# 128 bytes of gap between the five parts of the low weights in SBUF, on a two-stack transformer kernel

## The chip, the cores and the metric

The kernel runs on one core of a Trainium2 chip. The metric is device microseconds of one execution; lower is better. Before the change the median of three runs was 2239.13 us (2238.23 to 2242.41).

## The reference, cut to what matters

Two stacks of layers run one after the other on 256 tokens of width 1024, in float32. The first stack has two layers of differential attention, a state-space mixer, gated linear attention, a gated feed-forward network (FFN, width 2816) and a gated projection. The second has four layers of stick-breaking, block or sliding-window attention and the same kind of FFN, each modulated by a vector that comes from `ada_w_2`. Nearly all of the work is `tokens @ weights`:

```python
proj = a @ w_in[i]
h = h + mix @ w_out[i]
h = h + (silu(f @ w_ffn_gate[i]) * (f @ w_ffn_up[i])) @ w_ffn_down[i]
lam = exp(sum(lq1 * lk1)) - exp(sum(lq2 * lk2)) + lambda_init
```

The last line matters only because its four small inputs are the array `lam_in` of the kernel.

## The kernel before

**The split product.** TensorE multiplies in a reduced float32 format (F32R), so each large product is made of three: weights and activations are each the sum of a high part (the value rounded to F32R) and a low part (the rest), and the kernel adds high x high, high x low and low x high. The helper `three` issues them, always in this order, as three matmuls of 256 columns, each with its own weight load (lines 718, 719 and 720):

```python
pe.matmul(dst, w_hi[:, w, cols], hi, start=start, stop=False, skip_group_check=True)
pe.matmul(dst, w_hi[:, w, cols], lo, start=False, stop=False, skip_group_check=True)
return pe.matmul(dst, w_lo[:, w, cols], hi, start=False, stop=stop, skip_group_check=True)
```

The same products stand in another order in lines 787, 788 and 791 (the first query and key of a layer). Lines 869 to 871 and 1059 to 1061 use two neighbouring parts of `w_hi` and `w_lo` at once as the moving operand, for values that are wanted by token.

**Where the weights come from.** SyncE's queue loads blocks of 128 x 1024 weights (512 KB) into the eleven slots of `wslot`. ScalarE makes the high part of a slot (line 1389, `w_hi<-wslot`). VectorE makes the low part, in `low` and `low_of` (lines 1931 and 1922) and in two more places (lines 1937 and 1973), and so frees the slot:

```python
dve.tensor_tensor(w_lo[:, part, :], wslot[:, n, :], w_hi[:, part, :], ALU.subtract).then_inc(slot_used[n], 1)
```

`w_hi` and `w_lo` hold five parts each, as rows of 1024 floats (4096 bytes) in each partition. In an FFN, parts 0 to 3 take the gate and up blocks of two steps in turn, and part 4 the down block. `w_lo` is declared right behind `w_hi`, so a low part lies 20,480 bytes behind its high part. `h_hi`, `h_lo`, `mid_hi`, `mid_lo`, `y_hi` and `y_lo` are the split activations, the moving operand of the three matmuls.

**The order.** The engines' programs are written out by hand, phase by phase, with semaphores between them; FFN steps run in loops of two steps, and in five of the six FFNs each loop pass also makes a piece of the modulation vector on VectorE and ScalarE and turns it with four small TensorE transposes (line 728, `bank<-const,ysq`).

**The small array that moves.** `lam_in` (2048 bytes in each partition) gets the four lambda vectors by four loads of the setup (line 568) and is read once, in line 2419, into `lam_tmp`. `z_sb` has the same size; its first use of its own is in the state-space mixer (line 1650).

Of the kernel before, what the change touches and what calls it, by code (L numbers as in the profile page):

```python
# [21 lines left out]
F32R = mybir.dt.float32r  # L22
# [6 lines left out]
P = 128  # L29
D = 1024  # L30
# [5 lines left out]
DEPTH = 2  # L36
# [82 lines left out]
PART_DOWN = 4  # L119
# [140 lines left out]
def two_stacks(nc, a, table_dram, cols, out):  # L260
    phases = schedule()
    ctx = ExitStack()
    with ctx:
        ctx.enter_context(nc.allow_non_contiguous_dma(reason="small parameters"))

        def sb(name, shape, dt=F32):
            return ctx.enter_context(nc.sbuf_tensor(name, shape, dt))
# [20 lines left out]
        z_sb = sb("z_sb", [P, 2, S])  # L288
# [14 lines left out]
        cum = sb("cum", [P, 8])  # L303
        wend = sb("wend", [P, 4])
        w_hi = sb("w_hi", [P, PART_DOWN + 1, D], F32R)
        w_lo = sb("w_lo", [P, PART_DOWN + 1, D], F32R)
        const = sb("const", [P, table_dram.shape[1]])
        ada_bias = pcol[:, 2:4, :].rearrange("p n c -> p (n c)")
        lam_in = sb("lam_in", [P, DEPTH, 4, 64])
        lam_tmp = sb("lam_tmp", [P, DEPTH, 2, 64])  # L310
        lam = sb("lam", [P, DEPTH, 4])
        neg_lam = sb("neg_lam", [P, DEPTH])
# [2232 lines left out]
```

## Time and profile before

| what | value |
|---|---|
| median of three runs | 2239.13 us (2238.23 to 2242.41) |
| the profiled execution's own time | 2245.8 us |
| its span (first to last instruction) | 2244.0 us |
| TensorE, matmuls (PE) | 2139.9 us busy, 95% of the span |
| TensorE, weight loads (PEld, beside the matmuls) | 2032.7 us, 91% |
| VectorE (DVE) | 1565.3 us, 70% |
| ScalarE (ACT) | 1161.0 us, 52% |
| mean granted TensorE clock | 0.986 of full speed |

Matmuls overlap in the records: the end of each is modelled, and the next one starts before it. What a matmul costs in a dense run is therefore the time from one start to the next, not its length.

### The profile page before, as it was taken

The numbers are of one execution on the slowest core, as the hardware profiler recorded it, in microseconds if no ns is written. First come the engines' busy times: TensorE is split into PE (matmuls) and PEld (weight loads), VectorE is DVE, ScalarE is ACT, GpSimd is POOL, SyncE is SP. The second block draws the span as 40 slices with busy tenths as digits, with TensorE's granted clock in tenths as the row PEclk, the third lists the DMA queues.
The fourth block names the chain that finished last, engine by engine and source line by source line (L and its number), as shares of the span: only waits on it lengthen the run. The fifth ranks groups of instructions, "written<-read, shape, count | busy, mean of one in ns | idle before, by whom it ended". The sixth has DMA issues, their size and how long they took to land.

```text
span 2244.0 us, 44682 instructions
## 1 busy us (share of the span) xinstructions
PE 2139.9 (95%) x17278; PEld 2032.7 (91%) x17278; DVE 1565.3 (70%) x2508; ACT 1161.0 (52%) x2163; POOL 0.2 (0%) x4
## 2 busy tenths in 40 slices
PE   7899999999999999998999999999898999998999
PEld 6788899987889999897999887999787999898999
DVE  6586788756857887666887666788677885665554
ACT  4455554545455455565454545455465545665443
POOL 0000000000000000000000000000000000000000
PEclk9999999999999999999999999999999999999999
DMA  5554599845445998543999443899434996543665
GB/s 151 133 155 142 167 306 307 253 114 130 135 132 190 311 305 247 150 128 96 309 307 283 130 141 105 274 307 303 109 104 147 312 307 200 153 119 101 187 181 149
DMA packets 546489, 436.49 MB, mean 195 GB/s; under 512 B 27680, under 2 KB 472264, under 8 KB 546248
## 3 DMA queue, kind: packets, MB, share of 16 engines
q1 hardware_dynamic: 545208, 433.16, 63.8%
q8 instruction: 78, 1.28, 0.2%
q10 hardware_dynamic: 1168, 1.77, 0.2%
q14 instruction: 35, 0.29, 0.0%
HBM read 433.82 MB, written 1.05 MB: 194 GB/s over the span
## 4 chain that ended last, share of the span: by engine, by line
PE 82%; DVE 8%; ACT 5%; issue 1%; DMA 1%; DVEq 1%; SPq 1%; ACTq 0%
PE bank L718 13%; PE bank L719 13%; PE bank L720 13%; PE acc L718 8%; PE acc L719 7%; PE acc L720 7%; PE bank L936 2%; PE bank L1258 2%; ACT w_hi L1389 1%; DVE w_lo L1931 1%; PE bank L946 1%; PE bank L787 1%; PE bank L788 1%; PE bank L791 1%; PE bank L728 1%
## 5 line engine op out<-in xcount | busy, mean ns | idle before, releaser
L1389 ACT ACTIVATE w_hi<-wslot 128x1024 fp32r<-128x1024 f32 x606 | 628.0, 1055 | 504.3 <-PE acc L720 218.8
L718 PE MATMUL bank<-h_hi,w_hi 128*128 128x256 f32 x2784 | 791.6, 284 | 16.3 <-DVE w_lo L1922 7.6
L720 PE MATMUL bank<-h_hi,w_lo 128*128 128x256 f32 x2784 | 777.6, 279 | 0.0
L719 PE MATMUL bank<-h_lo,w_hi 128*128 128x256 f32 x2784 | 777.6, 279 | 0.0
L1931 DVE TENSOR_TENSOR w_lo<-wslot,w_hi 128x1024 fp32r<-128x1024 f32 x412 | 493.1, 1220 | 193.6 <-ACT w_hi L1389 193.1
L718 PEld LDWEIGHTS bank<-h_hi,w_hi 128*128 128x128 f32 x2784 | 529.9, 190 | 31.6 <-DVE w_lo L1922 13.4
L719 PEld LDWEIGHTS bank<-h_lo,w_hi 128*128 128x128 f32 x2784 | 524.5, 188 | 2.2 <-issue 1.7
L720 PEld LDWEIGHTS bank<-h_hi,w_lo 128*128 128x128 f32 x2784 | 523.9, 188 | 0.0
L718 PE MATMUL acc<-mid_hi,w_hi 128*128 128x256 f32 x1120 | 319.4, 285 | 7.3 <-DVE mid_lo L2467 4.0
L719 PE MATMUL acc<-mid_lo,w_hi 128*128 128x256 f32 x1120 | 313.8, 280 | 0.0
L720 PE MATMUL acc<-mid_hi,w_lo 128*128 128x256 f32 x1120 | 313.8, 280 | 0.0
L1881 DVE SCALAR_TENSOR_TENSOR head_work<-wslot,c_act,head_work 128x512 f32<-128x512 f32 x288 | 216.4, 751 | 26.0 <-issue 4.3
L718 PEld LDWEIGHTS acc<-mid_hi,w_hi 128*128 128x128 f32 x1120 | 214.1, 191 | 10.2 <-DVE w_lo L1931 4.5
L719 PEld LDWEIGHTS acc<-mid_lo,w_hi 128*128 128x128 f32 x1120 | 211.3, 189 | 0.0
L720 PEld LDWEIGHTS acc<-mid_hi,w_lo 128*128 128x128 f32 x1120 | 211.0, 188 | 0.0
L1922 DVE TENSOR_TENSOR w_lo<-wslot,w_hi 128x1024 fp32r<-128x1024 f32 x114 | 136.5, 1219 | 15.2 <-ACT w_hi L1389 14.4
L718 PE MATMUL acc<-y_hi,w_hi 128*128 128x256 f32 x384 | 120.2, 313 | 9.6 <-DVE y_lo L2277 3.9
L719 PE MATMUL acc<-y_lo,w_hi 128*128 128x256 f32 x384 | 111.6, 291 | 0.0
L720 PE MATMUL acc<-y_hi,w_lo 128*128 128x256 f32 x384 | 111.5, 290 | 0.0
L2464 DVE TENSOR_TENSOR mid<-silu_g,bank 128x256 f32<-128x256 f32 x132 | 54.7, 415 | 66.8 <-ACT silu_g L1814 66.8
L718 PEld LDWEIGHTS acc<-y_hi,w_hi 128*128 128x128 f32 x384 | 77.5, 202 | 20.4 <-issue 14.0
L1814 ACT ACTIVATE silu_g<-bank 128x256 f32<-128x256 f32 x132 | 48.9, 370 | 89.5 <-PE bank L720 70.2
(293 smaller groups left out, 3030.4 us busy)
## 6 DMA issues: line engine op xcount, KB each, us to landing
wslot<-in_ada_w_dram SPq DMA_DIRECT2D x192, 512.0 KB, 5.9
wslot<-in_ffn_w_gate_dram SPq DMA_DIRECT2D x88, 512.0 KB, 4.9
wslot<-in_ffn_w_up_dram SPq DMA_DIRECT2D x88, 512.0 KB, 5.5
wslot<-in_ffn_w_down_dram SPq DMA_DIRECT2D x88, 512.0 KB, 4.1
wslot<-in_w_in_dram SPq DMA_DIRECT2D x72, 512.0 KB, 5.3
wslot<-in_sb_w_in_dram SPq DMA_DIRECT2D x48, 512.0 KB, 5.0
wslot<-in_w_ffn_gate_dram SPq DMA_DIRECT2D x44, 512.0 KB, 5.0
wslot<-in_w_ffn_up_dram SPq DMA_DIRECT2D x44, 512.0 KB, 5.5
```

What stands on the lines that cost most here:

```text
L718: pe.matmul(dst, w_hi[:, w, cols], hi, start=start, stop=False, skip_group_check=True)
L719: pe.matmul(dst, w_hi[:, w, cols], lo, start=False, stop=False, skip_group_check=True)
L720: return pe.matmul(dst, w_lo[:, w, cols], hi, start=False, stop=stop, skip_group_check=True)
L728: mm = pe.transpose(B(3, P * m, P * m + P), ada_rows[:, P * m:P * m + P], ident)
L936: mm = pe.matmul(B(2 + t, 384, 512), hT[:, k, P * t:P * t + P], wk(2, k), start=(k == 0), stop=(k == KT - 1))
L1258: mm = pe.matmul(B(0, 0, 256), C("ones"), sqT[:, k, :], start=(k == 0), stop=(k == KT - 1))
L1389: return act.activation(dst, src, ACT.Copy)
L1814: act.activation(silu_g[:, b, :], B(b, 0, 256), ACT.Silu).then_inc(sem["silu_ready"], 1)
L1881: return dve.scalar_tensor_tensor(out=out, in0=x, scalar=scalar, in1=y, op0=op0, op1=op1)
L1922: dve.tensor_tensor(w_lo[:, part, :], wslot[:, n, :], w_hi[:, part, :], ALU.subtract)\
L1931: dve.tensor_tensor(w_lo[:, part, :], wslot[:, n, :], w_hi[:, part, :], ALU.subtract).then_inc(slot_used[n], 1)
L2464: dve.tensor_tensor(mid[:, b, :], silu_g[:, b, :], B(b, 256, 512), ALU.mult).then_inc(sem["mid"], 1)
```

## The change

Each part of `w_lo` gets a row of 4096 + 128 bytes, of which the kernel uses the first 4096; `w_hi` keeps its rows of 4096. The array grows from 20,480 to 21,120 bytes in each partition. To have room, `lam_in` is no longer an array of its own but a view of `z_sb`. By the order of declaration, `const` then starts 640 bytes later, and what stands behind it 1,408 bytes earlier.

```diff
         w_hi = sb("w_hi", [P, PART_DOWN + 1, D], F32R)
-        w_lo = sb("w_lo", [P, PART_DOWN + 1, D], F32R)
+        w_lo = sb("w_lo", [P, PART_DOWN + 1, D + 32], F32R)[:, :, 0:D]
         const = sb("const", [P, table_dram.shape[1]])
         ada_bias = pcol[:, 2:4, :].rearrange("p n c -> p (n c)")
-        lam_in = sb("lam_in", [P, DEPTH, 4, 64])
+        lam_in = z_sb[:, :, :].rearrange("p l (n c) -> p l n c", n=4)
```

No instruction is added, removed or moved. On VectorE, in the setup, the row that reads the lambda vectors has another source:

```order
@@ -26,5 +26,5 @@
 L2415 COPY pcol<-bank 128x80
 L2415 COPY pcol<-bank 128x96 x2
-L2419 TENSOR_TENSOR lam_tmp<-lam_in 128x256
+L2419 TENSOR_TENSOR lam_tmp<-z_sb 128x256
 L2421 TENSOR_REDUCE lam<-lam_tmp 128x2x2
 L1881 SCALAR_TENSOR_TENSOR head_work<-ysq,head_work 128x512 x3
```

It stands where it stood. On SyncE's queue, behind the load of the constants, the four loads that fill it have another target:

```order
@@ -14,8 +14,8 @@
 L565 DMA const<-table 128x2624
 L478 DMA wslot<-in_w_in_dram 128x8x128
-L568 DMA lam_in<-in_da_lambda_q_dram 128x2x64
-L568 DMA lam_in<-in_da_lambda_k_dram 128x2x64
-L568 DMA lam_in<-in_da_lambda_q_dram 128x2x64
-L568 DMA lam_in<-in_da_lambda_k_dram 128x2x64
+L568 DMA z_sb<-in_da_lambda_q_dram 128x2x64
+L568 DMA z_sb<-in_da_lambda_k_dram 128x2x64
+L568 DMA z_sb<-in_da_lambda_q_dram 128x2x64
+L568 DMA z_sb<-in_da_lambda_k_dram 128x2x64
 L568 DMA skip_all<-in_ssd_d_dram 128x16
 L568 DMA dt_bias<-in_ssd_dt_bias_dram 128x16
```

They keep their place and shape; TensorE, ScalarE and GpSimd have the same rows as before.

## Rows read from the trace of the kernel before

**Rows 1.** The page: busy time by engine, and the chain that ended last.

```profile
PE 2139.9 (95%) x17278; PEld 2032.7 (91%) x17278; DVE 1565.3 (70%) x2508; ACT 1161.0 (52%) x2163; POOL 0.2 (0%) x4
...
PE 82%; DVE 8%; ACT 5%; issue 1%; DMA 1%; DVEq 1%; SPq 1%; ACTq 0%
```

**Rows 2.** Busy time in two FFN stretches: start:end, length, engines, granted clock, DMA.

```profile
270.00:450.00 180.00, 179.43 (x1518) 178.42 (x1517) 142.39 (x184) 93.77 (x190) 0.00 (x0) 1.00 0.92 289
...
2040.00:2240.00 200.00, 199.48 (x1650) 197.12 (x1648) 103.39 (x139) 87.32 (x125) 0.00 (x0) 0.99 0.54 155
```

**Rows 3.** Timeline of PE, 1134 to 1147 us: first and last of 117 matmuls.

```profile
1133.82 0.28 PE L718 MATMUL acc<-mid_hi,w_hi 128*128 128x256 f32 x1
...
1146.96 0.28 PE L720 MATMUL bank<-h_hi,w_lo 128*128 128x256 f32 x1
```

**Rows 4.** Timeline of PE, 1102 to 1114 us: first and last of 104 matmuls.

```profile
1101.77 0.28 PE L720 MATMUL bank<-h_hi,w_lo 128*128 128x256 f32 x1
...
1113.90 0.28 PE L718 MATMUL bank<-h_hi,w_hi 128*128 128x256 f32 x1
```

**Rows 5.** Tile w_lo, 1134 to 1147 us: ns min/median/max, first and last start.

```profile
L720 PE MATMUL bank<-h_hi,w_lo x28: 276/276/276, 1135.1 to 1147.0; 128*128 128x256 f32 x28
...
L1931 DVE TENSOR_TENSOR w_lo<-wslot,w_hi x5: 1218/1220/1225, 1133.2 to 1144.5; 128x1024 fp32r<-128x1024 f32 x5
```

**Rows 6.** Tile w_lo, 1102 to 1130 us.

```profile
L720 PE MATMUL bank<-h_hi,w_lo x55: 281/281/283, 1101.8 to 1129.8; 128*128 128x256 f32 x55
...
L1931 DVE TENSOR_TENSOR w_lo<-wslot,w_hi x10: 1215/1219/1226, 1101.5 to 1127.4; 128x1024 fp32r<-128x1024 f32 x10
```

**Rows 7.** The page's costliest groups: busy us, mean ns, idle before.

```profile
L720 PE MATMUL bank<-h_hi,w_lo 128*128 128x256 f32 x2784 | 777.6, 279 | 0.0
...
L720 PE MATMUL acc<-mid_hi,w_lo 128*128 128x256 f32 x1120 | 313.8, 280 | 0.0
```

**Rows 8.** Groups of VectorE by shape: busy us, mean ns, idle before.

```profile
L1931 DVE TENSOR_TENSOR w_lo<-wslot,w_hi 128x1024 fp32r<-128x1024 f32 x412 | 493.1, 1220 | 193.6 <-ACT w_hi L1389 193.1
...
L2399 DVE TENSOR_TENSOR h_lo<-hT,h_hi 128x256 fp32r<-128x256 f32 x32 | 12.7, 419 | 0.0
L2042 DVE TENSOR_TENSOR head_work<-head_work 128x512 f32<-128x512 f32 x18 | 12.5, 693 | 1.3
```

**Rows 9.** Tile w_hi, 0 to 22 us: ScalarE's part of it.

```profile
L1389 ACT ACTIVATE w_hi<-wslot x2: 1042/1050/1057, 11.3 to 14.4; 128x1024 fp32r<-128x1024 f32 x2
```

**Rows 10.** Tile w_hi, 1102 to 1130 us: ScalarE's part of it.

```profile
L1389 ACT ACTIVATE w_hi<-wslot x9: 1059/1061/1066, 1103.8 to 1126.3; 128x1024 fp32r<-128x1024 f32 x9
```

**Rows 11.** Tile w_lo, whole span: every matmul group that reads it.

```profile
L720 PE MATMUL bank<-h_hi,w_lo x2784: 276/281/416, 39.4 to 2231.6; 128*128 128x256 f32 x199
...
L720 PE MATMUL acc<-mid_hi,w_lo x1120: 276/281/415, 188.3 to 2237.8; 128*128 128x256 f32 x187
...
L720 PE MATMUL acc<-y_hi,w_lo x384: 276/276/416, 64.8 to 2044.0; 128*128 128x256 f32 x192
...
L788 PE MATMUL bank<-h_hi,w_lo x240: 276/281/368, 22.9 to 2058.4; 128*128 128x256 f32 x120
...
L720 PE MATMUL acc<-h_hi,w_lo x128: 281/281/282, 440.6 to 906.2; 128*128 128x256 f32 x128
...
L870 PE MATMUL bank<-w_lo,h_hi x128: 276/276/283, 920.5 to 2013.6; 128*128 128x256 f32 x128
...
L1061 PE MATMUL bank<-w_lo,h_hi x64: 276/279/284, 165.5 to 648.0; 128*128 128x256 f32 x64
```

**Rows 12.** Tile lam_in, whole span: its one reader.

```profile
L2419 DVE TENSOR_TENSOR lam_tmp<-lam_in x1: 424/424/424, 25.1 to 25.1; 128x256 f32<-128x256 f32 x1
```

**Rows 13.** Tile z_sb, whole span: its first writer.

```profile
L1650 ACT ACTIVATE z_sb<-bank x4: 597/597/597, 127.3 to 595.3; 128x512 f32<-128x512 f32 x4
```

**Rows 14.** Waits of VectorE: waiter, for whom, us in total, times, longest.

```profile
DVE w_lo L1931 <- ACT w_hi L1389: 193.1, 149, 3.2
```

## The prediction

> **What bounds the kernel now.** I read the page first, then stretches by window, then single instructions. The page shows TensorE busy 95% of the span, and 82% of the chain that ended last is TensorE [rows 1]. The windows show where: in an FFN it never stops (179.43 of 180 us, 199.48 of 200), while VectorE has room (142.39 of 180, 103.39 of 200) and so has ScalarE [rows 2]. Time is therefore won or lost by the step of a split matmul, or by a wait of TensorE on a low weight. VectorE, which makes the low weights, itself stands still 193.1 us in front of that operation because ScalarE's high part is late [rows 14]; a shorter subtraction there would mostly lengthen this wait.
>
> **What can depend on where a part lies.** An offset adds no work. It can act only if two accesses of SBUF that run side by side hinder each other. Before, all these arrays are in step: slots and parts follow each other by 4096 bytes, and `w_lo` lies 5 x 4096 behind `w_hi`. After, part p of `w_lo` is shifted by 128 x p bytes, 0 for the first and 512 for the fifth. Three engines touch it or its neighbours, and each has its own rows.
>
> *VectorE* reads a slot and the high part and writes the low part, three streams in step, so if equal offsets cost anything it shows here. An operation of 256 elements takes 419 ns, one of 512 takes 693, the subtraction of 1024 takes 1220 [rows 8]. From 256 to 512 that is 274 / 256 = 1.07 ns an element, from 512 to 1024 527 / 512 = 1.03, although the three operations work on arrays with other distances between them. The subtraction pays nothing extra now, so there is nothing to take away. It is also the same in two stretches of dense TensorE work, 1220 and 1219 ns, with 1215 to 1226 as the extremes [rows 5, 6]. With 606 subtractions of 1.22 us at stake, a loss is bounded by the spread of those rows: 11 ns x 606 = 6.7 us of VectorE's time; behind VectorE's waits and spare time in the FFNs I take 0 of it, at most a third (2 us).
>
> *ScalarE* writes the high parts, which don't move. Its 1024 elements take at most 1057 ns before TensorE's first split matmul, and 1061 (1059 to 1066) beside dense matmuls [rows 9, 10]; so some 4 ns an operation is what the company costs, 606 x 4 = 2.4 us over the run on an engine with half its time free. Value taken: 0. The Trainium skill (SBUF — State Buffer, "Who interferes with whom") says that of the engines only VectorE and GpSimd contend for a port pair, and that TensorE and ScalarE never wait on anyone. By that rule the whole change is worth 0; by the row, where ScalarE does seem to lose 4 ns, it is worth at most 2.4 us, hidden. The rule speaks against any effect of this change, on either side.
>
> *TensorE* is the one engine whose step is not constant. In a dense run from 1134 us on, 117 matmuls start within 13.14 us: 13.14 / 116 = 113.3 ns [rows 3]. In another from 1102 us on, 104 start within 12.13 us: 12.13 / 103 = 117.8 ns [rows 4]. The records' modelled lengths tell the two paces apart, 276 ns in the fast one and 281 in the slow [rows 5, 6]. Both stretches are passes of the same FFN loop, on the same slots, parts and activations. So the pace is not fixed by the addresses alone: it is set when TensorE starts anew and then kept through all parts. That is the main reason why I expect no effect. It does not prove that the addresses play no part in it, because in this trace all split operands stand at one relative offset, and the change is the first to break that for the low weights.
>
> **The bound on TensorE's side.** Groups that read `w_lo`: 2784 + 1120 + 384 + 240 + 128 + 128 + 64 = 4848 matmuls [rows 11]; with the two high ones of each triple 14,544. The share at the slow pace follows from the mean lengths: (279 - 276) / 5 = 0.6 of the 2784 and (280 - 276) / 5 = 0.8 of the 1120 [rows 7]; with the medians of the smaller groups (276 for 384 and 128, 281 for 240 and 128) about 0.6 of all, 8,700 slow and 5,800 fast. All at the fast pace would save 8,700 x 4.5 ns = 39 us, all at the slow one would cost 5,800 x 4.5 = 26 us. With 82% of the chain on TensorE that is 32 and 21 us of the time; if only the third matmul of each triple changed, 11 and 7. Value taken: 0, from the two loop passes above.
>
> **The rest.** Lines 869 to 871 and 1059 to 1061 read two parts in one instruction, whose second half now starts 4224 instead of 4096 bytes further; 192 such low matmuls [rows 11], and one pace step on each would be 192 x 4.5 ns = 0.9 us, taken as 0. `lam_in` in `z_sb`: four loads of the same size at the same place in the queue, one reader at 25.1 us [rows 12], and the first other writer of `z_sb` at 127.3 us [rows 13], 102 us later, so no wait arises; 0, and if the reader were late the mixer would still be 100 us away. `const` and the small arrays move by multiples of 128 bytes and keep their strides: 0. No instruction, wait or transfer is added, so nothing new is queued behind anything.
>
> **Sum:** 0 against the profiled execution, 2244.0 us of span and 2245.8 us in all. That execution is 6.7 us slower than the median of the runs shown, 2239.13 us, so the same zero is applied to the median: 2239 us. About 0.2% (4.5 us) is what a measurement of this kernel can tell from no change; the three runs before lie 4.2 us apart.
>
> **The rivals.**
> *Faster: the padding breaks a collision of the low weight load with the streaming activations.* For it: TensorE has a slow pace that nothing in the program explains, and every split operand sits at one relative offset. Against it: the fast pace occurs at those same offsets. Price: 7 to 32 us less, from a part of the low third to all of the slow matmuls, 2207 to 2232 us; likeliest near 11 (2228 us). The Trainium skill (TensorE: Matmul & The Clock Gate, "Back-to-back issue gap") gives N / 2.4 + 2.5 ns for a warm matmul alone, an estimate of 109.2 ns for 256 columns. This trace's 113.3 and 117.8 are above it, and the page gives no offset of the weights as a reason.
> *Slower: the shifted low weights push the fast stretches into the slow pace.* Same place, other sign: the fast stretches are in the same loops, and the new offsets of parts 1 to 4 may meet what offset 0 missed. Price: 7 us (low third) to 21 us (all), 2246 to 2260 us. It decides from 4.5 us / 4.5 ns = 1000 matmuls on the path that fall from one pace to the other, 7% of the split ones. Against it: VectorE, ScalarE and TensorE work on many other pairs of arrays with other offsets, without a row that is longer for its shape.
> *The change does not do what it says:* there was no conflict to remove. That is my forecast itself.
>
> **How the numbers follow.** No effect within 0.2%: 0.62, since VectorE's and ScalarE's rows leave no room and TensorE's pace differs at equal addresses. Faster: 0.22; slower: 0.16, as there are more slow matmuls to gain from than fast ones to lose, and the same doubt for both. Likeliest time 2239 us, its own range 2234.5 to 2243.6. For 8 in 10 I go into both tails to about half of each, down to 2220 and up to 2252: 0.62 + half of 0.22 + half of 0.16 = 0.81.
>
> **What would show it.** Right: low subtractions still 1215 to 1226 ns, split matmuls with lengths of 276 and 281 in the same loop passes, shares as before, and the setup unchanged. Wrong: one of the two lengths gone or its share much changed; a third length for line 720 alone, since its weight load is the one that moved; or a difference between parts 0 and 4 and parts 1 to 3. A subtraction of another length would mean that I misread VectorE's rows; a longer wait of TensorE on `w_lo` that its cover was thinner than I took it.

## The result

The changed kernel takes 2217.98 us (median; 2215.38 to 2218.44) against 2238.68 us before in the same comparison: ratio 0.9906, 95% interval 0.9886 to 0.9926. It is about 21 us faster. The forecast was no change; the time lies 2 us below the range.

The page of the changed kernel, with the busy times, the chain that ended last and the costliest groups, answers to [rows 1, 7]:

```profile
span 2213.6 us, 44682 instructions
...
PE 2106.6 (95%) x17278; PEld 1999.6 (90%) x17278; DVE 1567.1 (71%) x2508; ACT 1161.8 (52%) x2163; POOL 0.2 (0%) x4
...
PE 81%; DVE 8%; ACT 5%; DMA 2%; issue 1%; DVEq 1%; SPq 1%; ACTq 0%
...
L720 PE MATMUL bank<-h_hi,w_lo 128*128 128x256 f32 x2784 | 771.4, 277 | 0.0
...
L720 PE MATMUL acc<-mid_hi,w_lo 128*128 128x256 f32 x1120 | 309.6, 276 | 0.0
```

The span fell by 2244.0 - 2213.6 = 30.4 us (more than the medians differ: the profiled execution of before was one of its slower ones, that of the change its fastest), TensorE's busy time by 33.3 us, with the same 17,278 matmuls. VectorE and ScalarE are as busy as before. So no wait of TensorE went away; the matmuls themselves follow each other faster. The groups that read `w_lo`, over the whole span (ns min/median/max, first and last start), against [rows 11]:

```profile
L720 PE MATMUL bank<-h_hi,w_lo x2784: 276/276/415, 39.0 to 2201.0; 128*128 128x256 f32 x199
...
L720 PE MATMUL acc<-mid_hi,w_lo x1120: 276/276/283, 189.5 to 2207.4; 128*128 128x256 f32 x187
...
L720 PE MATMUL acc<-y_hi,w_lo x384: 276/278/415, 64.3 to 2020.0; 128*128 128x256 f32 x192
...
L788 PE MATMUL bank<-h_hi,w_lo x240: 276/276/285, 23.3 to 2034.2; 128*128 128x256 f32 x120
...
L720 PE MATMUL acc<-h_hi,w_lo x128: 276/276/281, 437.9 to 897.1; 128*128 128x256 f32 x128
...
L870 PE MATMUL bank<-w_lo,h_hi x128: 278/280/284, 911.3 to 1989.5; 128*128 128x256 f32 x128
...
L1061 PE MATMUL bank<-w_lo,h_hi x64: 277/280/282, 166.6 to 643.4; 128*128 128x256 f32 x64
```

Four medians of 281 became 276, the length of the fast pace. Counted from start to start over all 14,544 split matmuls in the trace, 8,322 steps of 116 to 120 ns (the slow pace) became 1,814; 6,508 x 4.5 ns = 29 us, nearly the whole difference of the spans. Three groups got a little longer: the instructions that take two parts at once (medians 276 to 280 and 279 to 280) and the output product of the attention layers and mixers (`acc<-y_hi`, 276 to 278).

Before, the last FFN (its window is in [rows 2]) ran at the slow pace from its first restart at 2062 us to the next pause at 2235 us. One of its largest groups between 2060 and 2200 us, by line, shapes, count, busy us and mean ns:

```profile
L720 PE MATMUL bank<-h_hi,w_lo 128*128 128x256 f32 x262 | 73.6, 281 | 0.0
```

After, the timeline of TensorE in one stretch of it (first and last of 108 matmuls) reads:

```profile
2111.78 0.28 PE L719 MATMUL acc<-mid_lo,w_hi 128*128 128x256 f32 x1
...
2123.90 0.28 PE L718 MATMUL bank<-h_hi,w_hi 128*128 128x256 f32 x1
```

12.12 / 107 = 113.3 ns a step; the stretch of [rows 4] gave 117.8.

The other engines do not set the pace. Between 2075 and 2200 us the steps of the kernel before average 117.8 ns both where VectorE and ScalarE stand idle (188 steps) and where both are busy (232 steps); those of the change average 113.3 ns in both cases (189 and 235 steps).

### The profile page after: what moved, and what is told of

It is laid out like the page before. It is cut to its first block, busy times and chain, and to the rows that moved or that the text cites. A ratio compares the mean times of both kernels' runs of the same rounds, so it can differ in the third digit from the quotient of the medians.

```text
span 2213.6 us, 44682 instructions
## 1 busy us (share of the span) xinstructions
PE 2106.6 (95%) x17278; PEld 1999.6 (90%) x17278; DVE 1567.1 (71%) x2508; ACT 1161.8 (52%) x2163; POOL 0.2 (0%) x4
## 4 chain that ended last, share of the span: by engine, by line
PE 81%; DVE 8%; ACT 5%; DMA 2%; issue 1%; DVEq 1%; SPq 1%; ACTq 0%
PE bank L718 13%; PE bank L720 13%; PE bank L719 13%; PE acc L718 8%; PE acc L719 7%; PE acc L720 7%; PE bank L936 2%; PE bank L1258 2%; ACT w_hi L1389 1%; DVE w_lo L1931 1%; PE bank L788 1%; PE bank L787 1%; PE bank L791 1%; DMA wslot<-in_ffn_w_down_dram 1%; PE bank L728 1%
## 5 line engine op out<-in xcount | busy, mean ns | idle before, releaser
L1931 DVE TENSOR_TENSOR w_lo<-wslot,w_hi 128x1024 fp32r<-128x1024 f32 x412 | 495.2, 1222 | 172.1 <-ACT w_hi L1389 170.6
L718 PEld LDWEIGHTS bank<-h_hi,w_hi 128*128 128x128 f32 x2784 | 524.3, 188 | 30.0 <-DVE w_lo L1922 12.3
```

## The experiments

All kernels keep `lam_in` in `z_sb`, as the change does. They differ in the unused arrays (`gap`, with the number of floats in a row) declared ahead of one array, which move that array and all behind it; apart from e7 the low parts are 4096 bytes apart again. The edits are shown against the kernel before with `lam_in` moved, those of e1 and e7 against the change. The table gives distances; that they are what counts is the result of e9 and e17. Every array of the built program starts at a multiple of 32 bytes. `w_hi` starts 16,448 bytes behind `h_hi`, which is 64 modulo 256; the other split activations lie at multiples of 1024 from `h_hi`, the low weights at multiples of 4096 from the high ones. *High* and *low* are the offsets of the weights to the activations modulo 256, *const* the shift of the constants modulo 512 (the small arrays behind them shift with them). A *triple* is the three matmuls of one split product, a *tile* eight triples. *Locked* counts, of 66 tiles that start behind a pause of TensorE or behind the four transposes of line 728 (`acc<-mid`; 60 are down tiles of the FFNs, 48 of these behind the transposes, and 6 are output products of the first stack's mixers), those whose seven later triples all run at the slow pace or slower (229 ns or more from first to third start; the fast pace gives 227). Tiles with triples of some 427 ns are not counted; they lie in stretches of a low granted clock (0.69 from 636 to 640 us before). Each ratio is to the runs of the kernel before in the same comparison, whose medians lie between 2238.7 and 2245.2 us, so close ratios of different comparisons should not be ranked.

| kernel | high | low | const | median us | ratio to before (95%) | locked |
|---|---|---|---|---|---|---|
| before | 64 | 64 | 0 | 2238.68 | 1 | 40 |
| the change | 64 | 64, 192, 64, 192, 64 | 128 | 2217.98 | 0.9906 (0.9886 to 0.9926) | 7 |
| e1 | 64 | 64 | 128 | 2223.58 | 0.9936 (0.9916 to 0.9955) | 6 |
| e2 | 64 | 192 | 128 | 2217.94 | 0.9904 (0.9885 to 0.9923) | 0 |
| e3 | 64 | 64 (+512) | 0 | 2239.33 | 0.9999 (0.9983 to 1.0015) | 40 |
| e4 | 192 | 192 | 128 | 2254.87 | 1.0062 (1.0038 to 1.0087) | 57 |
| e5 | 64 | 64 | 128 | 2222.86 | 0.9912 (0.9884 to 0.9940) | 8 |
| e6 | 64 | 64 | 0 | 2240.66 | 0.9993 (0.9975 to 1.0012) | 35 |
| e7 | 64 | 64, 192, 64, 192, 64 | 0 | 2224.48 | 0.9925 (0.9898 to 0.9952) | 32 |
| e8 | 64 | 192 | 0 | 2217.52 | 0.9888 (0.9860 to 0.9916) | 0 |
| e9 | 192 | 192 | 0 | 2261.61 | 1.0098 (1.0070 to 1.0126) | 62 |
| e10 | 64 | 128 | 0 | 2273.76 | 1.0147 (1.0125 to 1.0170) | 66 |
| e11 | 64 | 64 (+256) | 0 | 2240.99 | 0.9998 (0.9980 to 1.0017) | 37 |
| e12 | 64 | 96 | 32 | 2272.91 | 1.0148 (1.0123 to 1.0172) | 66 |
| e13 | 128 | 128 | 0 | 2274.67 | 1.0150 (1.0126 to 1.0174) | 66 |
| e14 | 0 | 0 | 0 | 2289.94 | 1.0211 (1.0185 to 1.0237) | 64 |
| e15 | 192 | 64 | 0 | 2258.82 | 1.0085 (1.0056 to 1.0115) | 36 |
| e16 | 128 | 0 | 0 | 2274.25 | 1.0139 (1.0118 to 1.0160) | 66 |
| e17 | 192 | 192 | 0 | 2263.32 | 1.0086 (1.0065 to 1.0106) | 65 |

**e1: everything of the change but the spacing.**

```diff
-        w_lo = sb("w_lo", [P, PART_DOWN + 1, D + 32], F32R)[:, :, 0:D]
+        w_lo = sb("w_lo", [P, PART_DOWN + 1, D], F32R)
+        gap = sb("gap", [P, 160])
         const = sb("const", [P, table_dram.shape[1]])
```

> The low parts stand as before, 4096 bytes apart; 640 unused bytes behind them keep const and all later arrays where the change put them, and lam_in lies in z_sb. Theory A (the offset of the low parts against the other operands of the three matmuls lets TensorE leave its slow pace): no gain, 2239 us, two thirds of the FFN's loop passes at the slow pace again. Theory B (the gain comes from the other arrays that moved, or from any small shift that draws the paces anew): 2218 us or another time clearly off 2239.

2223.58 us: most of the gain without touching a low weight. Theory A as the only cause fell. Only 6 restarts lock instead of 40.

**e2, e3: all low parts moved by 128 or 512 bytes.**

```diff
+        gap = sb("gap", [P, 32])
         w_lo = sb("w_lo", [P, PART_DOWN + 1, D], F32R)
```

(128 floats in e3.)

> All five low parts 128 bytes later, with rows of 4096 bytes again, so each low part has the same new offset to its high part. Theory A: at least the gain of the change, 2218 us or some 3 us less, since parts 0 and 4 (offset 0 and 512 in the change) now leave the slow pace too. Theory C (it is the spacing of the low parts among each other that counts, for example VectorE writing one part while TensorE loads another): no gain, 2239 us. Theory B: anything.

> All five low parts 512 bytes later, rows of 4096 bytes. In the trace of the change a slow stretch that starts in part 4, whose offset is 512, goes on through that part and ends in the next one. Theory A with a period of 512 bytes: no gain, 2239 us, slow stretches that last until TensorE's next restart. Theory A without such a period (any other place helps): 2218 us.

e2 gives the change's time without any spacing between the parts, so spacing among them (theory C) is not what counts; none of the 66 tiles locks. The constants moved too here; e8 takes that out. e3 gives nothing: 512 bytes act as none.

**e4: high and low parts moved together by 128.**

```diff
+        gap = sb("gap", [P, 32])
         w_hi = sb("w_hi", [P, PART_DOWN + 1, D], F32R)
```

> High and low parts both 128 bytes later, with nothing between them: the low parts keep their offset to the high ones, and both get a new one to the activations h, mid and y. Theory A1 (what counts is the weights' offset to the streaming activations): a change, 2218 us or below, or slower if the new offset is worse. Theory A2 (what counts is that the low weights stand otherwise than the high ones): 2239 us.

Slower than before. This fits an offset to the activations that matters (A1), a bad one when all weights have it; the constants moved here as well, which e9 takes out.

**e5, e6: the constants alone, by 128 and 512 bytes.**

```diff
+        gap2 = sb("gap2", [P, 32])
         const = sb("const", [P, table_dram.shape[1]])
```

(128 floats in e6.)

> Low parts untouched; the constants alone start 128 bytes later (the change moved them by 640, which is 128 more than a multiple of 512). Theory E (TensorE's pace at a restart depends on where the constants lie, since the FFN's restarts come right behind four transposes with the identity matrix of that table): about 2224 us, as with the 640 bytes of the first experiment, with most FFN restarts fast and slow stretches that still never end by themselves. Rival R (the first experiment's gain came from lam_in in z_sb, from the small arrays, or was a lucky draw of paces): 2239 us.

> Low parts untouched; lam_in lies in z_sb and the constants start 512 bytes later. Theory E with a period of 512 bytes: 2239 us and the paces of the kernel before. Rival R (lam_in in z_sb or any new place of the constants is enough): 2224 us.

e5 repeats e1's gain and e6 has none, so it was neither `lam_in` in `z_sb` nor a lucky draw. The small arrays behind the constants moved with them and are not ruled out. In the groups of the two pages the slow pace shows by the mean length, e5 first, then e6:

```profile
L720 PE MATMUL bank<-h_hi,w_lo 128*128 128x256 f32 x2784 | 772.5, 277 | 0.0
```

```profile
L720 PE MATMUL bank<-h_hi,w_lo 128*128 128x256 f32 x2784 | 776.3, 279 | 0.0
```

**e7, e8: the low parts' effect by itself, with the constants at their old place modulo 512.** e7 keeps the change's rows of 4224 bytes; e8 moves all parts by 128.

```diff
         w_lo = sb("w_lo", [P, PART_DOWN + 1, D + 32], F32R)[:, :, 0:D]
+        gap2 = sb("gap2", [P, 96])
         const = sb("const", [P, table_dram.shape[1]])
```

```diff
+        gap1 = sb("gap1", [P, 32])
         w_lo = sb("w_lo", [P, PART_DOWN + 1, D], F32R)
+        gap2 = sb("gap2", [P, 96])
         const = sb("const", [P, table_dram.shape[1]])
```

> The change's rows of 4224 bytes for the low parts, but with the constants 1024 bytes later instead of 640, so that they keep their old place within 512 bytes. Theory A plus E (two separate effects: the low parts' offset ends slow stretches, the constants' place decides how restarts begin): a gain, since parts 1 to 3 still end slow stretches, but less than the change's, 2220 to 2228 us. If the constants did it all: 2239 us. If the low parts did it all: 2218 us.

> All low parts 128 bytes later, constants 512 bytes later, that is at their old place within 512 bytes. Theory A: every slow stretch ends within about five triples of matmuls whatever the restart, so 2216 to 2221 us. If the constants' place were needed for the gain: 2235 us or more.

Both gain; e7 less, as theories A and E together say. How a slow stretch ends shows in e7. The low parts' matmuls of a down tile (`acc`, part 4) and of the gate tile behind it (part 0 or 2) between 1124 and 1129.1 us, and then from 1129.9 us on, in the up tile (part 1 or 3) and what follows:

```profile
L720 PE MATMUL acc<-mid_hi,w_lo x8: 281/281/281, 1123.8 to 1126.2; 128*128 128x256 f32 x8
...
L720 PE MATMUL bank<-h_hi,w_lo x8: 281/281/281, 1126.6 to 1129.1; 128*128 128x256 f32 x8
```

```profile
L720 PE MATMUL bank<-h_hi,w_lo x23: 276/276/280, 1129.8 to 1140.0; 128*128 128x256 f32 x23
...
L720 PE MATMUL acc<-mid_hi,w_lo x8: 276/276/276, 1132.1 to 1134.5; 128*128 128x256 f32 x8
```

Slow through two whole tiles whose low parts are shifted by 512 and by 0 or 256; fast from the first triples of the odd part on, and still fast when part 4 comes again, 3 us later. An odd part ends the slow pace, and an even one does not bring it back. This is the rule in e7: of its 22 tiles locked behind the transposes, 21 stay slow for exactly the sixteen triples of the down and the gate tile and leave the slow pace in the first triple of the up tile; the last one met a pause first. In the kernel before, all 31 locked there stay slow until TensorE's next restart. The changed kernel shows how an even part keeps the slow pace in an attention layer, where TensorE restarts in part 4; first the change (1270 to 1273.2 us), then e8, whose part 4 is shifted by 128 (1269.4 to 1272.6 us):

```profile
L720 PE MATMUL acc<-y_hi,w_lo x8: 281/281/284, 1270.7 to 1273.2; 128*128 128x256 f32 x8
```

```profile
L720 PE MATMUL acc<-y_hi,w_lo x8: 276/276/281, 1270.0 to 1272.4; 128*128 128x256 f32 x8
```

**e9 to e12: what was slow in e4, and how fine the offset counts.** e9 puts e4's gap ahead of `w_hi` and 96 floats ahead of `const`. e10 and e11 put 16 and 64 floats ahead of `w_lo`, and fill up to 512 bytes ahead of `const`. e12 puts 4 and 124 floats there; as every array starts at a multiple of 32 bytes, that moves the low parts by 32 bytes and the constants by 544, not by the 16 and 512 that its expectation names. e10:

```diff
+        gap1 = sb("gap1", [P, 16])
         w_lo = sb("w_lo", [P, PART_DOWN + 1, D], F32R)
+        gap2 = sb("gap2", [P, 112])
         const = sb("const", [P, table_dram.shape[1]])
```

> High and low parts 128 bytes later together, as in the fourth experiment, but the constants at their old place within 512 bytes. That experiment was slower than before, with 57 of the 66 restarts behind the transposes locked in the slow pace and none leaving it after its first triple. If the new offset of the weights to the activations does that: slow again, 2250 to 2256 us. If it was the constants standing at the weights' own offset: 2240 us or less. Slow stretches should never end by themselves in either case, since low and high parts stand alike.

> All low parts 64 bytes later, constants 512 bytes later. If every offset that is no multiple of 512 lets the pace recover: 2216 to 2222 us, few slow stretches longer than some five triples. If it takes 128 bytes or more (a coarser grain): 2240 us.

> All low parts 256 bytes later, constants 512 bytes later. In the run with padded rows and the constants at their old place, slow stretches went on through whole gate tiles (parts 0 and 2, offsets 0 and 256) and ended in the first triples of the up tiles (parts 1 and 3, 128 and 384). If 256 does not help either (a period of 256 bytes): 2240 us and slow stretches without end. If it does: 2216 to 2222 us, and the gate tiles in question were part 0.

> All low parts 16 bytes later, constants 512 bytes later: the smallest step tried. If the offset counts in grains of 64 or 128 bytes: 2240 us. If four floats are enough to part the two streams: 2216 to 2225 us.

e9: the weights' offset makes e4 slow, not the constants; the time lies 6 us above the 2250 to 2256 expected. One group over the whole span (min/median/max) in e8, then in e9:

```profile
L720 PE MATMUL acc<-mid_hi,w_lo x1120: 276/276/283, 189.1 to 2208.7; 128*128 128x256 f32 x187
```

```profile
L720 PE MATMUL acc<-mid_hi,w_lo x1120: 276/279/415, 190.1 to 2250.9; 128*128 128x256 f32 x187
```

e11: 256 bytes act as none for the low parts, so the period there is 256, which also fits the even parts of e7 (shifted by 0, 256, 512). e10 and e12 came out worse than either expectation: every restart locks. In e12 the constants stand elsewhere too, so how much of it is the 32 bytes of the low parts was not separated.

**e13 to e17: against what the offset counts.** e13 and e14 put 16 and 48 floats ahead of `w_hi`; e15 32 ahead of `w_hi` and 32 more ahead of `w_lo`; e16 16 and 32; all fill up to 512 bytes ahead of `const`. e17 moves the activations instead:

```diff
+        gap0 = sb("gap0", [P, 32])
         mid_hi = sb("mid_hi", [P, 2, S], F32R)
...
+        gap1 = sb("gap1", [P, 96])
         w_hi = sb("w_hi", [P, PART_DOWN + 1, D], F32R)
```

> High and low parts 64 bytes later together, constants 512 bytes later. Seen from the activations, modulo 256, the weights then lie at 128 instead of 64 (before) or 192 (the ninth experiment). If the offset to the streaming activations decides: a time of its own, far from before, below 2215 us if 128 is a free place, or above 2260 us if it is a bad one. If only the offset between low and high decides: 2239 us, as before, since that is 0.

> High and low parts 192 bytes later together: at offset 0 modulo 256 to the activations. If the offset to the activations decides: a time of its own, and with the run before it the good and bad places of the four are known. If only the offset between low and high decides: 2239 us.

> The high parts 128 bytes later, the low parts 256, which acts as 0: the low parts are at their old offset to the activations (64 modulo 256) and the high ones at 192. If slow stretches end because low and high parts stand 128 bytes apart: about 2218 us, as when the low parts alone moved. If it matters that the low weights are at 192: slower, 2250 us or more, since two of three loads now stand where both stood in the ninth experiment.

> High parts 64 bytes later (128 modulo 256 from the activations), low parts 192 later (0 from them), 128 apart from each other. If the 128 between low and high is what matters: 2218 us. If each offset to the activations counts by itself: the mean of what the two runs with both parts at 64 and at 192 give.

> The six split activation arrays 128 bytes later, high and low weights and the constants 512 bytes later, that is at their old place modulo 256. From the activations the weights then lie at 192 modulo 256, as in the ninth experiment (2261.6 us), where the weights had moved instead. If only the offset between weight and activation counts: 2256 to 2266 us, nearly all split matmuls at the slow pace, slow stretches without end. If the place of the weights or of the constants by itself counts: 2239 us.

e13 and e14 are far from the kernel before, though high and low parts stand alike in them. e17 agrees with e9 (1.0086 and 1.0098, overlapping intervals) although there the weights moved and here the activations: what counts is the distance between the weights and the activations modulo 256. e15 and e16 say that 128 bytes between high and low are not enough. e16 also misses its other expectation, the mean of e13 and e14 (2282 us): the offsets of high and low parts do not act each by itself. The pair high 64, low 192 is the good one, and its mirror image is slow. In e14, with the weights at 0, the timeline of TensorE from 2112 to 2124 us (first and last of 102 matmuls) reads

```profile
2111.78 0.28 PE L719 MATMUL bank<-h_lo,w_hi 128*128 128x256 f32 x1
...
2123.90 0.28 PE L718 MATMUL acc<-mid_hi,w_hi 128*128 128x256 f32 x1
```

12.12 / 101 = 120.0 ns a step, a third pace; e10, e12, e13 and e16 have no steady pace there, their steps scatter. None of the layouts beats e8, e2 and the change, which stand at 2217.5 to 2218.0 us.

## Why the prediction was wrong

**The step that failed** is in the part on TensorE: "the pace is not fixed by the addresses alone: it is set when TensorE starts anew and then kept through all parts. That is the main reason why I expect no effect", and from it "Value taken: 0". The first half held. At equal addresses a restart can go either way (in the kernel before, 40 of 66 restarts locked, 19 were fast from their second triple on). But I took "kept through all parts" for a property of TensorE, and it was one of the layout: every weight load stood at one offset to the activations. Where the low loads stand 128 bytes elsewhere, a slow stretch ends within a few triples: no restart locks in e2 and e8, against 40, and all 66 tiles are at the fast pace from their sixth triple on at the latest. The row that looked like a proof of no dependence showed only that the places of weights and activations alone don't decide the start. The text had named this gap ("the change is the first to break that") and then priced it at 0. Of its signs of being wrong two came: the share of the slow pace fell, and the parts differ, though odd from even and not 0 and 4 from 1 to 3.

**A second term was taken as 0 and is not.** "`const` and the small arrays move by multiples of 128 bytes and keep their strides: 0." The change moves them by 640 bytes, and that alone is worth most of the gain: 0.9936 in e1 and 0.9912 in e5, while 512 bytes give 0.9993 in e6. It changes how restarts begin (6 and 8 locked tiles instead of 40), most visibly behind the four transposes of line 728, where 31 of 48 tiles locked before, 1 in e1 and none in e5. Whether it is the identity matrix they use or an array behind it that counts was not separated.

**The two do not add.** The constants alone give 0.9912 to 0.9936 (e5, e1), the padding alone 0.9925 (e7), both 0.9906. Either way most slow steps go (2,821 are left in e1, 2,734 in e5, 3,046 in e7, 1,814 in the change, 1,514 in e8), and what can be had is bounded by them: about 8,700 slow matmuls were estimated ahead, 8,322 are counted, and the bound of 32 us of the rival held. Its mechanism ("the padding breaks a collision of the low weight load with the streaming activations") was the nearer one, its likeliest price, 11 us from the low third alone, too small: when a lock ends, all three matmuls of a triple are faster, so the whole triple counts. The range was cut at half of that tail, 2 us too early.

**Right:** VectorE. The subtraction takes 1222 ns on average after and 1220 before [rows 8], so padding neither took away nor made a collision there, and its wait for ScalarE's high part fell from 193.1 to 170.6 us (against [rows 14]):

```profile
L1931 DVE TENSOR_TENSOR w_lo<-wslot,w_hi 128x1024 fp32r<-128x1024 f32 x412 | 495.2, 1222 | 172.1 <-ACT w_hi L1389 170.6
```

ScalarE, the setup and `lam_in` in `z_sb` were right at 0 too (e6). What dense matmuls cost ScalarE was read too small, though: over the whole trace its operation on 1024 elements takes 1057 ns on average where at least eight matmuls start during it (512 operations) and 1044 where none does (13), some 13 ns and not 4. That is 8 us over 606 operations, hidden before and after alike (1058 ns after). The two-part instructions lose a little: 192 low matmuls, median 276 or 279 to 280, below 1 us.

**The rival on the other side** had the right place as well: e9 and e17 are slower by 1% with nothing but another offset. It would have decided for most other layouts tried here; 32, 64 or 128 bytes in the wrong array cost 0.9 to 1.5%, 192 bytes before both weights 2.1%.

**The rule of the Trainium skill** (SBUF — State Buffer, "Who interferes with whom"), that TensorE never waits on anyone, made this change worth 0 in the prediction. As far as the other engines go the trace agrees: the step is 117.8 ns with VectorE and ScalarE idle and with both busy. But taken as a price for the whole change, it left out what TensorE's own two operands may do to each other. On these, another section of the Trainium skill (TensorE: Matmul & The Clock Gate, "Step-by-step: what each phase is for") says that loading the next weights takes no read bandwidth from the running matmul. The runs speak against that: with the same instructions the step goes from 113.3 to 120.0 ns by the distance of the two operands alone. They do not show where the two reads meet.

**What stays open.** Shown is the dependence on the distance of weights and activations; what in the chip causes it, and why with a period of 256 bytes, no run here shows. Why offset 64 has two paces and its restarts can go either way, and why the mirror image of the good pair is slow, is not explained.

## What to carry to other kernels

A step of one engine that takes two values at the same addresses is not proof that addresses don't matter; it says only that they don't decide alone. Look for a persistent state, and price its end as well as its start. When a matmul loads new weights every time, the distance between the weight and the activation arrays is a tuning parameter worth some 3% here (2217.5 to 2289.9 us), and since every array declared later moves along, a layout experiment needs the control that moves only those.

## What the runs showed of the hardware

- The step of a matmul of 256 columns with its own weight load depends on the distance of weights and activations modulo 256 bytes: 113.3 ns at best, 117.8 in the second pace of the kernel before, 120.0 at distance 0 (e14). 64 bytes more or less are enough to change the time (e10, e13), perhaps 32 (e12, 1.0148, where the constants moved too), and 256 and 512 bytes of the low weights are as none (e11, e3).
- The pace of a restart lasts. In the last FFN before, no pause came between 2062 and 2235 us, and the slow pace stayed: 1,465 matmuls x 4.5 ns = 6.6 us from one restart. Behind the transposes it is 144 matmuls until the next restart, 0.6 us each time.
- The spread of the kernel before (2233 to 2251 us over the comparisons) goes with how much of it runs slow, as far as four profiles tell: the runs without effect e6, e3 and e11 were profiled at 2233.0, 2234.1 and 2247.4 us of span with 6,918, 6,952 and 8,942 slow steps, the kernel before at 2244.0 us with 8,322. At 4.5 ns a step that is some 6 of the 10 to 11 us between e3 or e6 and the kernel before; the rest is not explained.
